# LayerNorm sums in four 32-column groups, held weight loads, a reordered w_out, and old rows copied later

**Trace summary.** The page is one execution under the profiler, slowest core; times in us unless marked ns, Lnnn a source line. Parts: engine busy times, 40 slices in busy tenths (PEclk is TensorE's granted clock), DMA queues, the critical chain, the costliest instruction groups (busy, mean ns, idle before and its releaser), DMA issues.

```text
span 2153.9 us, 39828 instructions; the slowest of 8 cores (2138.7 to 2153.9 us)
## 1 busy us (share of the span) xinstructions
PE 2079.5 (97%) x13440; PEld 1018.7 (47%) x13440; DVE 1267.1 (59%) x2360; ACT 901.9 (42%) x1775; POOL 395.3 (18%) x533
## 2 busy tenths in 40 slices
PE   6899999999999999999999999999999999999997
PEld 2344444444344444444454555555554545555554
DVE  3456477733547487734665558885156465687823
ACT  3236255522237255532337435553132372465512
POOL 1000024410000034410000003442000000044410
PEclk9999999999999999999999999999999999999999
DMA  7853434444753444455986423334358543233334
GB/s 150 170 117 72 79 67 78 74 70 93 170 117 72 79 79 79 83 144 104 217 184 148 83 43 77 60 72 82 66 120 183 133 72 66 53 60 70 67 67 109
DMA packets 81894, 211.44 MB, mean 98 GB/s; under 512 B 16320, under 2 KB 31936, under 8 KB 81344
## 3 DMA queue, kind: packets, MB, share of 16 engines
q0 software_dynamic: 39456, 133.71, 35.6%
q1 hardware_dynamic: 37120, 65.75, 11.5%
q10 hardware_dynamic: 5120, 9.43, 1.5%
HBM read 284.79 MB, written 16.78 MB: 140 GB/s over the span
## 4 chain that ended last, share of the span: by engine, by line
PE 84%; SPq 5%; DMA 3%; DVE 3%; issue 2%; ACT 2%; ACTq 0%; DVEq 0%; POOLq 0%
PE bank L631 30%; PE bank L446 30%; PE bank L678 14%; PE bank L522 5%; SPq L705 4%; DMA shift<-aext 3%; PE bank L482 2%; PE bank L435 2%; DVE h L989 1%; PE bank L533 1%; PE bank L536 0%; DMA wslot<-w_in 0%; DVE pm L1244 0%; DMA x<-tokens 0%; DVE x L989 0%
## 5 line engine op out<-in xcount | busy, mean ns | idle before, releaser
L631 PE MATMUL bank<-h,wslot 128*128 128x512 bf16 x2816 | 616.1, 379 | 5.2 <-DVE x L1272 4.6
L446 PE MATMUL bank<-h,wslot 128*128 128x510 bf16 (+1 forms) x2976 | 584.7, 349 | 3.0 <-DVE pm L1244 2.0
L631 PEld LDWEIGHTS bank<-h,wslot 128*128 128x128 bf16 x2816 | 271.5, 98 | 328.0 <-issue 6.4
L446 PEld LDWEIGHTS bank<-h,wslot 128*128 128x128 bf16 x2976 | 269.6, 97 | 291.4 <-issue 16.3
L1296 DVE SCALAR_TENSOR_TENSOR accg<-bank,fw,accg 128x510 f32<-128x510 f32 (+1 forms) x440 | 294.2, 669 | 102.2 <-ACT accg L939 101.7
L678 PE MATMUL bank<-act,wslot 128*128 128x510 bf16 (+1 forms) x1760 | 339.6, 348 | 0.0
L1384 POOL TENSOR_TENSOR act<-acc,gl 128x510 bf16<-128x510 f32 (+1 forms) x220 | 246.5, 1121 | 396.0 <-ACT gl L921 348.9
L1296 DVE SCALAR_TENSOR_TENSOR acc<-bank,fw,acc 128x510 f32<-128x510 f32 (+1 forms) x440 | 293.2, 666 | 11.5 <-ACT acc L939 11.2
L752 ACT ACTIVATE sg<-bank 128x510 f32<-128x510 f32 (+1 forms) x240 | 126.9, 533 | 303.3 <-PE bank L446 213.8
L721 ACT ACTIVATE sq<-x 128x510 bf16<-128x510 f32 (+1 forms) x184 | 100.6, 560 | 358.3 <-DVE x L1318 252.1
L678 PEld LDWEIGHTS bank<-act,wslot 128*128 128x128 bf16 x1760 | 160.6, 98 | 159.7
(11 more groups left out here) (102 smaller groups left out, 1577.3 us busy)
## 6 DMA issues: line engine op xcount, KB each, us to landing
wslot<-w_up POOLq DMA_DIRECT2D x88, 512.0 KB, 6.3
wslot<-w_in POOLq DMA_DIRECT2D x80, 512.0 KB, 7.1
shift<-aext SPq DMA_DIRECT2D x256, 105.1 KB, 3.7
wslot<-w_down POOLq DMA_DIRECT2D x32, 512.0 KB, 7.1
shift<-aext SPq DMA_DIRECT2D x240, 65.6 KB, 3.2
wslot<-w_conv_out POOLq DMA_DIRECT2D x16, 512.0 KB, 7.0
wslot<-w_out POOLq DMA_DIRECT2D x16, 512.0 KB, 7.0
wslot<-w_down POOLq DMA_DIRECT2D x16, 384.0 KB, 8.5
```

The lines of the kernel that those rows point to most:

```text
L446: ins = nc.tensor.matmul(K.bank[b][:, 0:t.n], lhsT=w[:, kc, 128 * cc:128 * (cc + 1)], rhs=src[:, kc, t.lo:t.lo + t.n], start=(kc == 0), st ...
L631: return nc.tensor.matmul(K.bank[b][:, 0:2 + t.n if one else 10 * NWIN], lhsT=w[:, kc, 128 * cc:128 * (cc + 1)], rhs=rhs, start=(kc == 0), ...
```

**Starting point.**

| | before |
|---|---|
| time, median of 3 runs | 2153.12 us (2150.76 to 2336.16) |
| profiled execution | 2155.39 us |
| span of its slowest core (core 4) | 2153.9 us |
| spans of the 8 cores | 2138.7 to 2153.9 us |
| TensorE matmul busy | 2079.5 us, 97% |
| VectorE busy | 1267.1 us, 59% |
| ScalarE busy | 901.9 us, 42% |
| GpSimd busy | 395.3 us, 18% |
| DMA moved | 211.44 MB, mean 98 GB/s |

**Reference program.**

```python
h = rmsnorm(x, norm1_g)
z = h @ w_in                                  # (D -> 5D), D = 1024
a = za * jax.nn.sigmoid(zg)
a, new_conv = causal_dwconv(a, prev_conv, conv_dw)      # 31 taps per channel
a = layernorm(a + conv_b, ln_g, ln_b)         # mean and variance over 1024 channels
a = jax.nn.silu(a) @ w_conv_out
p, new_pool = multiscale_pool(zp, prev_pool, pos0)
p = grouped_linear(p, w_pool) * pool_scale
m = jax.nn.sigmoid(gate_a) * a + jax.nn.sigmoid(gate_b) * p
x = x + m @ w_out
h2 = rmsnorm(x, norm2_g)
up, new_ffn = causal_dwconv(h2 @ w_up, prev_ffn, ffn_dw)   # 3 taps
x = x + (jax.nn.gelu(g) * v) @ w_down
```

**Modification.**

- The sums of the LayerNorm use 32 columns of `onesD`. Mean and mean square of tiles 0 and 1 go to four 32-row groups of bank 6, and those of the narrow tile to two groups of bank 7. All tiles of a chunk are summed together, and ScalarE squares all tiles in the convolution stage. The statistics of all tiles are worked out at once, on 64 partitions, and two DMAs per tile spread them over 128 partitions. The order in which the tiles are normalized has new places.
- For chunks 0 and 1, half of the row copies are issued by GpSimd's queue (before, ScalarE's queue issued half for chunk 0 of group 0), and the following weight loads are held until the rows have landed. A later weight load (gate a, first) is held until the statistics are spread.
- In group 1 w_out takes its tiles in the order 0, 2, 1.
- The copies of old rows from the inputs to the outputs are issued in the up stage of group 1, where before they were issued in the convolution stage of group 0.
- At the start VectorE makes three of the eight squares of tile 1, and ScalarE runs a one-column Ln ahead of some norms.

```diff
@@ -328,9 +331,40 @@
     return [(d, t) for t in G.tiles for d in range(n)] + [(d, t) for d in range(n, NCH) for t in G.tiles]
+def out_tiles(G):
+    return G.tiles if G.nt == 2 else [G.tiles[0], G.tiles[2], G.tiles[1]]
 def by_tile(G):
-    return [(d, t) for t in G.tiles for d in range(NCH)]
+    return [(d, t) for t in out_tiles(G) for d in range(NCH)]
+def out_lag(G, d, t):
+    if G.nt == 2:
+        return t.idx
+    return {0: 0, 2: min(3, max(1, d)), 1: 3 if d == 0 else 1}[t.idx]
+def norm_bank(kind, G, t):
+    return (6, 6, 7)[t.idx] if kind == "n2" and G.nt == 3 else 6 + t.idx % 2
+def out_norms(G, d, t):
+    t0, t2 = G.tiles[0], G.tiles[-1]
+    if G.nt == 2:
+        plan = {3: (0,), 4: (1, 2), 5: (3, 4), 6: (5, 6), 7: (7,)} if t.idx == 1 else {}
+        return [(t0, c) for c in plan.get(d, ())]
+    if t.idx == 2:
+        return [(t0, c) for c in {5: (0,), 6: (1,), 7: (2,)}.get(d, ())]
+    if t.idx == 1:
+        return ([(t0, c) for c in {0: (3, 4), 1: (5, 6), 2: (7,)}.get(d, ())]
+                + [(t2, c) for c in {4: (0, 1), 5: (2, 3), 6: (4, 5), 7: (6, 7)}.get(d, ())])
+    return []
 def up_units(G):
...
@@ -347,38 +381,20 @@
-LN_PLAN = {2: ((0, 8, 5, 6, 1), (3, 1, 12, 14, 1)),
-           3: ((0, 8, 5, 6, 1), (3, 1, 13, 14, 1), (15, 2, 22, 24, 2))}
+STAT_HOOKS = {2: (4, 5), 3: (4, 6)}
+APPLY_HOOKS = {2: (7, 8, 9, 10, 11, 12, 13, 14, 15, 16, 17, 18, 18, 19, 20, 21),
+               3: (8, 9, 11, 12, 13, 14, 15, 17, 18, 19, 20, 21, 23, 24, 25, 26, 27, 27, 28, 28, 29, 29, 30, 30)}
 AHEAD = 2
-def ab_hook(G, t):
-    return LN_PLAN[G.nt][t.idx][2]
-def square_hook(G, t, c):
-    return LN_PLAN[G.nt][t.idx][0] + c // LN_PLAN[G.nt][t.idx][1]
-def sum_hook(G, t, c):
-    before = LN_PLAN[G.nt][t.idx - 1][2]
-    return max(square_hook(G, t, c) + 2, before + 1)
...
@@ -524,18 +545,27 @@
                     ins.then_inc(S["cv"].hit(i), 1)
                     freed[b] = (S["cs"], i)
-            def ln_sum(c, t):
-                i = (g, l, t.idx, c)
+            def ln_sums(c):
                 if c == 0:
                     pe.wait_ge(*freed[6])
                     pe.wait_ge(*freed[7])
-                pe.wait_ge(S["cs"], (g, l, c, t.idx))
-                nc.tensor.matmul(K.bank[6][:, 0:t.n], lhsT=K.onesD[:, :], rhs=K.cs[:, c, t.lo:t.lo + t.n],
-                                 start=(c == 0), stop=(c == NCH - 1))
-                pe.wait_ge(S["lsq"], i)
-                nc.tensor.matmul(K.bank[7][:, 0:t.n], lhsT=K.onesD[:, :], rhs=(K.sq + K.sqx)[sq_slot(K, ("ln",) + i)][:, 0:t.n],
-                                 start=(c == 0), stop=(c == NCH - 1)).then_inc(S["ls"].hit(i), 1)
-                freed[6] = freed[7] = (S["lvar"], (g, l, t.idx))
+                for t in G.tiles:
+                    pe.wait_ge(S["cs"], (g, l, c, t.idx))
+                    pe.wait_ge(S["lsq"], (g, l, t.idx, c))
+                for half in (0, 1):
+                    for t in G.tiles[:2]:
+                        src = K.cs[:, c, t.lo:t.lo + t.n] if half == 0 else (K.sq + K.sqx)[sq_slot(K, ("ln", g, l, t.idx, c))][:, 0:t.n]
+                        o = 64 * half + 32 * t.idx
+                        ins = nc.tensor.matmul(K.bank[6][o:o + 32, 0:t.n], lhsT=K.onesD[:, 0:32], rhs=src,
+                                               start=(c == 0), stop=(c == NCH - 1))
+                for t in G.tiles[2:]:
+                    for half in (0, 1):
+                        src = K.cs[:, c, t.lo:t.lo + t.n] if half == 0 else (K.sq + K.sqx)[sq_slot(K, ("ln", g, l, t.idx, c))][:, 0:t.n]
+                        ins = nc.tensor.matmul(K.bank[7][64 * half:64 * half + 32, 0:t.n], lhsT=K.onesD[:, 0:32], rhs=src,
+                                               start=(c == 0), stop=(c == NCH - 1))
+                ins.then_inc(S["ls"].hit((g, l, c)), 1)
+                freed[6] = freed[7] = (S["lvar"], (g, l))
             for c in range(2, NCH):
                 q, p = c // 2, 7 - c
...
@@ -856,19 +870,21 @@
                                 act.wait_ge(K.yold[t.idx], 3)
                                 nc.scalar.dma_start(out=K.x[:, 2 * k:2 * k + 2, t.lo:t.lo + t.n], in_=pair(K.ap["tokens"], G, t, k)
                                                     ).then_inc(K.xnew[t.idx].hit(k), 16)
-                for t in G.tiles:
-                    i = (g, l, t.idx)
-                    if h == ab_hook(G, t):
-                        act.wait_ge(S["ls"], i + (NCH - 1,))
-                        nc.scalar.activation(out=K.lnB[:, t.lo:t.lo + t.n], in_=K.bank[6][:, 0:t.n], func=AF.Copy)
-                        nc.scalar.activation(out=K.f[0][:, 0:t.n], in_=K.bank[6][:, 0:t.n], func=AF.Square).then_inc(S["lm2"].hit(i), 1)
-                    if h == ab_hook(G, t) + 1:
-                        act.wait_ge(S["lvar"], i)
-                        nc.scalar.activation(out=K.f[0][:, 0:t.n], in_=K.f[0][:, 0:t.n], func=AF.Ln,
-                                             bias=K.epsc[:, 0:1]).then_inc(S["lln"].hit(i), 1)
-                        act.wait_ge(S["lln"], i)
-                        nc.scalar.activation(out=K.lnA[:, t.lo:t.lo + t.n], in_=K.f[0][:, 0:t.n], func=AF.Exp,
-                                             scale=-0.5).then_inc(S["lsd"].hit(i), 1)
+                if h == STAT_HOOKS[G.nt][0]:
+                    act.wait_ge(S["ls"], (g, l, NCH - 1))
+                    for b, m, o, n in stat_parts(G):
+                        nc.scalar.activation(out=K.lns[64:64 + m, 1, o:o + n], in_=K.bank[b][0:m, 0:n], func=AF.Copy)
+                        nc.scalar.activation(out=K.lnv[64:64 + m, o:o + n], in_=K.bank[b][0:m, 0:n],
+                                             func=AF.Square).then_inc(S["lm2"].hit((g, l, b)), 1)
+                if h == STAT_HOOKS[G.nt][1]:
+                    act.wait_ge(S["lvar"], (g, l))
+                    for b, m, o, n in stat_parts(G):
+                        v = K.lnv[64:64 + m, o:o + n]
+                        nc.scalar.activation(out=v, in_=v, func=AF.Ln, bias=K.epsc[64:64 + m, 0:1]).then_inc(S["lln"].hit((g, l, b)), 1)
+                    for b, m, o, n in stat_parts(G):
+                        act.wait_ge(S["lln"], (g, l, b))
+                        nc.scalar.activation(out=K.lns[64:64 + m, 0, o:o + n], in_=K.lnv[64:64 + m, o:o + n], func=AF.Exp,
+                                             scale=-0.5).then_inc(S["lsd"].hit((g, l, b)), 1)
                 while hook[1] < min(applied(G, h - 1), NCH * G.nt):
...
@@ -1161,6 +1179,15 @@
                 if (g, l, t.idx) == (0, 0, 0):
                     for c in (0, 1):
                         past_a(G, l, c)
+                    for n, i in enumerate(DVE_SQUARES):
+                        dve.wait_ge(K.xpart[1][i[4] // 2], 0)
+                        if n == 2:
+                            dve.wait_ge(S["zsq"], DVE_SQUARES[0])
+                        b = G.tiles[1]
+                        x = K.x[:, i[4], b.lo:b.lo + b.n]
+                        nc.vector.tensor_tensor(out=K.sqx[n % 2][:, 0:b.n], in0=x, in1=x, op=ALU.mult).then_inc(S["sqv"].hit(i), 1)
+                if (g, l, t.idx) == (0, 0, 1):
+                    for c in (0, 1):
                         matrices(G, l, c)
             for t in second_tiles(G, l):
                 gated(1, t)
...
-                                                op=ALU.subtract).then_inc(S["lvar"].hit(i), 1)
-                    if h == ab_hook(G, t) + 1:
-                        dve.wait_ge(S["lsd"], i)
-                        B = K.lnB[:, t.lo:t.lo + t.n]
-                        nc.vector.scalar_tensor_tensor(out=B, in0=B, scalar=-1.0,
-                                                       in1=K.lnA[:, t.lo:t.lo + t.n], op0=ALU.mult,
-                                                       op1=ALU.mult).then_inc(S["lna"].hit(i), 1)
+                if h == STAT_HOOKS[G.nt][0]:
+                    for b, m, o, n in stat_parts(G):
+                        dve.wait_ge(S["lm2"], (g, l, b))
+                        v = K.lnv[64:64 + m, o:o + n]
+                        ins = nc.vector.tensor_tensor(out=v, in0=K.bank[b][64:64 + m, 0:n], in1=v, op=ALU.subtract)
+                    ins.then_inc(S["lvar"].hit((g, l)), 1)
+                if h == STAT_HOOKS[G.nt][1]:
+                    for b, m, o, n in stat_parts(G):
+                        dve.wait_ge(S["lsd"], (g, l, b))
+                        B = K.lns[64:64 + m, 1, o:o + n]
+                        nc.vector.scalar_tensor_tensor(out=B, in0=B, scalar=-1.0, in1=K.lns[64:64 + m, 0, o:o + n], op0=ALU.mult,
+                                                       op1=ALU.mult).then_inc(S["lna"].hit((g, l, b)), 1)
                 while hook[1] < min(applied(G, h), NCH * G.nt):
                     ln_apply(hook[1])
                     hook[1] += 1
...
@@ -1414,9 +1439,20 @@
                              ).then_inc(S["stin"].hit(("p", l)), 16)
```

(95 more changed lines are left out.)

49 lines of the change are left out of this document (21 added, 28 removed).

**Predicted.** The prediction took TensorE, busy for 97% of the span, to bound the kernel. Its terms, 21 + 16 + 4 - 5 = 36 us, taken from 2153 us gave 2117 us, with a range of 2101 to 2139 us.

**After the run.** Run time went down by 1.1%.

The changed kernel takes 2130.52 and 2131.64 us in its undisturbed runs, where the kernel before takes 2150.76 to 2157.47 us: a ratio of 0.989, 95% interval 0.9857 to 0.9924, so about 24 us or 1.1% faster. That is inside the 2% that counts as no clear difference, and outside the uncertainty of the measurement. In some runs (25 of the 38 of kernels with the new LayerNorm sums, 5 of the 36 of kernels without them) two or more cores ended late, 20 us to some hundred us after the others and at a lower granted TensorE clock, so the median of all five runs of the changed kernel is 2208.97 us, and where late cores hide a difference the stages or the other cores of the profiled executions are compared.

A forecast was written before the change was run, and what follows sets the result against it.

The forecast's parts named there:

- the sums: LayerNorm sums in column groups: four take about 0.22 us instead of 0.85, narrow tile's run in pairs; 21 us won.
- the row copies: Group 0 convolution: three quarters of 15.5 us of TensorE waits and some 6 us of slowed convolution return; 16 us won.
- w_out's order: Start of the up stage: the order takes most of TensorE's 4.6 us wait for VectorE's last additions; 4 us won.
- new waits: Longer chain to the first normalized tile, tile 1 of group 0 later before merge, mix stage loses slack; 5 us lost.
- The rival outcome: Held weight loads late for chunk 4 in four layer passes, statistics too: 68 us lost against 41 won, 2180 us.
- the likeliest case: Whole kernel: time within 2% of the kernel before, chance 0.63; faster by over 2% had 0.33, slower 0.04.

**Why the prediction came out as it did.**

**The outcome and its main cause.** The forecast was 2117 us, 36 us faster, out of 21 us for the sums, 16 for the row copies and 4 for w_out's order, less 5 for new waits. Measured were about 24 us on the slowest core, a ratio of 0.989, and 20.6 us as a mean over the cores. The main cause is the move of the old rows: alone in the kernel before it gave 14.3 us (2135.27 against 2149.58 us), with TensorE's waits for row copies down from 15.5 to 1.7 us. Most of the LayerNorm part's own gain was lost again in waits, which is why the time came out above the forecast. The old rows' 1.9 MB for each layer went through the DMA engines just when the row copies and the weights of group 0 were needed, and made a row copy land after 14.7 us and not after 6.3 us.

**The row copies, forecast 16 us: right, a little too small.** The reasoning was that three quarters of 15.5 us of waits and some 6 us of slowed convolution behind them would come back. The two convolution stages of group 0 are 16.1 and 6.6 us shorter. About 1.3 us in each of them is the sums (six pairs at 0.43 us against six sets at 0.22 us), and some 2.3 us of the first is the changed start, for which the forecast had no term. That leaves about 18 us. With the old rows moved and nothing else, the two stages were 11.0 and 5.3 us shorter, 16.3 us together. The forecast put the waits down to old rows and weights together, and the runs separate them. With the row copies and the held weight loads of the changed kernel put back to what they were, the two stages were 1.8 and 0.0 us longer; with the old rows put back instead, 9.2 and 3.6 us.

**The sums, forecast 21 us: about 20 us by count.** In a mix stage of group 0 ten pairs of sums (mean and mean square of one chunk and tile) at 0.43 us are replaced by two sets of four. The timeline of TensorE after shows what a set costs there:

```profile
144.14 0.59 PE L467 MATMUL bank<-pm,wslot 128*128 128x510 bf16 x2
144.66 0.39 PE L560 MATMUL bank<-cs,onesD 128*32 128x510 bf16 x2
144.67 0.39 PE L560 MATMUL bank<-sq,onesD 128*32 128x510 bf16 x1
144.67 0.39 PE L560 MATMUL bank<-sqx,onesD 128*32 128x510 bf16 x1
144.99 1.90 PE L467 MATMUL bank<-h,wslot 128*128 128x510 bf16 x8
```

Two matmuls at 0.215 us from 144.14 end their turn at 144.57; the sums start 0.09 us later, and the next product 0.33 us after them. So a set between two 128-column products costs 0.42 us, of which 0.2 is the change of the array's column width, twice. Ten pairs less two such sets are 4.3 - 0.84 = 3.5 us, and the stage is 3.4 and 3.5 us shorter. Beside the convolution, which has 32-column matmuls too, a set costs only its 0.22 us. The Trainium skill, "TensorEngine Tiling (Array Packing)", section "Key Properties", says that changing the tiling mode drains TensorE; the gaps of 0.1 us on either side agree with that. The forecast took 0.22 us everywhere. All 32 sets together save about 20 us by this count, an estimate from these durations (4.8 us for a pass of group 0, about 5 for one of group 1, whose narrow tile adds sums and sets).

**The step that failed: new waits, forecast 5 us.** They took about 15. The kernel before with the LayerNorm part alone had a mean span 5.1 us shorter, where its sums save 20 by count, and its measured ratio was 1.0025 (0.998 to 1.007). Two new chains did most of it, the first of them two thirds:

- The merge stage, 3.6 and 4.2 us in group 0 and 1.2 us twice in group 1, together 10.2 us. The forecast named tile 1 of group 0, "normalized later, just ahead of its use", and did not work out its length. It could have been: after the last product of one unit VectorE has four operations of 0.7 us and ScalarE one of 0.8 us, against 1.7 us of matmuls. Normalizing six chunks of this tile one unit earlier won 3.5 and 4.2 us back in these two stages.
- The mix stage of group 1, some 2 us: by the count of their sums its two passes should be 4.3 us shorter each, and they are 2.7 and 3.6 us shorter. The profile calls its wait one for `pm`, but the chain of what ended last shows what `pm` itself waited for, between 1131 and 1140 us of the kernel after (start, us, what):

```profile
1131.90 5.17 DMA lnab<-lns
...
1137.31 0.70 DVE f L1256
...
1138.71 0.69 DVE pm L1270
...
1139.54 0.92 PE bank L467 x3
```

The statistics are spread over the partitions by a DMA of 5.2 us. VectorE is idle for 4.02 us until it lands, at the first normalization, which needs it; behind that stands the `pm` that would free TensorE's bank, and VectorE doesn't get to it before 1138.71 us. TensorE waits 4.63 us here (the longest wait of this kind before was 3.58 us in this layer). That this chain is the cause is read from the trace; no kernel without the DMA was run. A chain that isn't on TensorE's path as such gets there through the order of VectorE's instructions. The forecast counted the DMA as latency before the first normalized tile, and not as a stop for all that VectorE does behind it.

The rest is about 1 us in each up stage of group 1 (1.1 and 0.6 us with the LayerNorm part alone), whose cause is open.

Such a wait costs more than its length when the clock falls. TensorE after, in stretches before, just behind and 10 us behind the wait of 4.63 us (us, TensorE busy, granted clock, share of the DMA engines, GB/s):

```profile
1120.00:1134.00 14.00, 12.99 (x83) 1.00 0.57 130
1139.50:1144.00 4.50, 4.46 (x12) 0.50 0.96 260
1148.00:1160.00 12.00, 11.97 (x70) 1.00 0.99 191
```

A granted clock of 0.50 is the lower level, 1.2 GHz; eight matmuls took 3.35 us there and 1.72 us at 2.4 GHz.

**w_out's order, forecast 4 us: wrong, a loss of 0.9 us.** In the changed kernel the wait at the up stage's first tile is gone, 2.1 us in each layer of group 1, and the up stages are 3.7 and 2.7 us longer. With the order alone put back the up stages were 2.4 and 2.5 us shorter and all before them 2.0 us longer; the rest of those 3.7 and 2.7 us is about the loss of 1.1 and 0.6 us named above. The forecast asked only whether the norms of the last tile still stood in the way, and not what else VectorE has to do once the up stage has begun: eight norms of the wide tile now delay the taps that free the banks.

**Not in the forecast: the end.** From the last operation of VectorE to the end of the span the eight cores took 7.4 us on average before and 11.6 us after, a loss of 4.3 us. The sync queue's waits for the last stores from 2100 us on show it on core 4, first before, then after (total us, times, longest us):

```profile
SPq L93 <- DMA y<-x: 5.2, 2, 3.7
```

```profile
SPq L93 <- DMA y<-x: 10.3, 2, 8.6
```

Nothing in the change touches these stores. The cores end closer together after the change (spans over 7.2 us against 15.2 us), so that their stores may meet in memory; but the kernel with the row copies put back has spans over 7.1 us and a tail of 8.5 us, so this is not shown. The other kernels that were run have 7.6 to 9.7 us, each in one profiled execution, and the cause stays open.

**The range and the chances.** 2131 us lies in the upper half of 2101 to 2139 us, and the likeliest case, within 2%, is what came. New waits (10 us more than forecast), w_out's order (5 us), the end (4 us) and the sums (1 us) went one way, the start (2 us) and the row copies (2 us) the other; 36 us less these 20 and plus these 4 is the 20 us by which the mean span fell. The rival outcome had the held weight loads late in all four layer passes, and the statistics as well. The first half did not happen: one wait of 0.8 us for a weight is all that the kernel after shows. The second half came in part, as the waits for `pm` of 4.63 and 5.01 us in the mix stages of group 1.

**What to carry to other kernels.**

Large copies that nobody waits for are the cheapest thing to move: look at what else is in the DMA queues in the stretch where TensorE waits for a transfer, before changing how that transfer is made. When work is taken off the bottleneck engine, work out the chain that feeds it at its new length, operation by operation, against the matmuls that cover it, and remember that an in-order engine which waits for a DMA also holds back everything queued behind it. An order that ends one wait should be followed one stage further, since the work that was hidden by it has to be done somewhere.

**What the runs showed that was not expected.**

- With tile 1 normalized earlier, cores 2 and 3 of the profiled execution had a granted clock of 0.81, which is neither of the two usual levels, and lost 20 us each against core 0 between the merge stage of group 1 and its up stage. The stretch from 1165 to 1180 us, on core 2 and on core 4 (us, TensorE busy, granted clock, share of the DMA engines, GB/s):

```profile
1165.00:1180.00 15.00, 15.00 (x59) 0.81 0.01 2
```

```profile
1165.00:1180.00 15.00, 15.00 (x77) 1.00 0.00 1
```

  Both run dense matmuls without a wait, and eight of them take 2.09 us on core 2 and 1.72 us on the other. The two late cores were 2 and 3 here and others in other runs.
- The change of the array's column width costs 0.09 to 0.11 us each way, so a set of four 32-column matmuls between wide ones costs 0.42 us and not 0.22 us.
- The DMAs that spread 32 partitions of statistics over 128, 255 KB each, landed after 5.2 us as a median, though they go from SBUF to SBUF.
